# Moving the second step of the first LayerNorm from VectorE to ScalarE and GpSimd in a fused decoder layer

**Profile.** One profiled execution on the slowest core, in us unless ns is written; L12 is line 12 of the kernel. 1 busy time (PEld: TensorE's weight loads), 2 busy tenths in 40 slices (PEclk: granted clock), 3 DMA queues, 4 the chain that ended last, 5 costly groups with the idle time before them and its releaser, 6 DMA issues.

```text
span 1075.0 us, 17345 instructions; the slowest of 8 cores (1058.4 to 1075.0 us)
## 1 busy us (share of the span) xinstructions
PE 986.9 (92%) x5188; PEld 484.0 (45%) x5188; DVE 676.3 (63%) x1087; ACT 346.7 (32%) x652; POOL 320.8 (30%) x266
## 2 busy tenths in 40 slices
PE   4887889879989987799999999999999999999987
PEld 1443434345444433344445445454454464344543
DVE  0287787885767777788854344565443444777875
ACT  1556364443557683322111111111111111233332
POOL 4524553235243222032244001331013000243444
PEclk9999978778999999899999999999999999999999
DMA  9834855747533365476677101643024000233343
GB/s 273 283 85 128 197 151 152 194 120 187 134 114 98 99 177 130 103 174 172 164 184 194 57 1 42 194 121 115 1 59 125 1 1 10 55 103 101 101 108 104
DMA packets 103291, 129.31 MB, mean 120 GB/s; under 512 B 66336, under 2 KB 71840, under 8 KB 103200
## 3 DMA queue, kind: packets, MB, share of 16 engines
q1 hardware_dynamic: 67296, 119.27, 37.9%
q10 hardware_dynamic: 35904, 8.92, 5.0%
HBM read 94.87 MB, written 17.83 MB: 105 GB/s over the span
## 4 chain that ended last, share of the span: by engine, by line
PE 74%; DVE 10%; issue 5%; DMA 4%; ACT 4%; POOL 2%; DVEq 1%; SPq 0%; ACTq 0%; POOLq 0%
PE psb L1647 15%; PE psb L1634 14%; PE psb L1665 14%; PE psb L701 8%; PE psb L692 6%; PE psb L1611 5%; PE psb L1686 5%; DMA R<-wl 2%; PE psb L776 1%; PE psb L1692 1%; DMA R<-xT 1%; DVE LF L1180 1%; PE psb L789 1%; DVE st L1816 1%; DVE SQ L1237 1%
## 5 line engine op out<-in xcount | busy, mean ns | idle before, releaser
L1665 PE MATMUL psb<-wds,actb 128*128 128x512 bf16 x748 | 179.1, 381 | 4.5 <-DVE actb L1880 2.8
L1634 PE MATMUL psb<-hT,wgs 128*128 128x512 bf16 (+2 forms) x880 | 180.1, 348 | 2.9 <-ACT sgt L1763 2.9
L1647 PE MATMUL psb<-hT,wus 128*128 128x512 bf16 (+2 forms) x880 | 181.1, 349 | 0.1
L1880 DVE TENSOR_TENSOR actb<-sgt,psb 128x512 bf16<-128x512 f32 (+2 forms) x110 | 66.7, 606 | 170.1 <-PE psb L1647 158.5
L1891 DVE TENSOR_TENSOR R<-psb,R 128x512 f32<-128x512 f32 x204 | 137.6, 688 | 46.9 <-PE psb L1665 38.0
L1763 ACT ACTIVATE sgt<-psb 128x512 f32<-128x512 f32 (+2 forms) x110 | 58.4, 531 | 327.8 <-PE psb L1634 311.6
L1634 PEld LDWEIGHTS psb<-hT,wgs 128*128 128x128 bf16 x880 | 85.8, 98 | 85.3 <-issue 3.8
L1647 PEld LDWEIGHTS psb<-hT,wus 128*128 128x128 bf16 x880 | 86.5, 98 | 77.7 <-issue 2.8
L1946 POOL TENSOR_TENSOR rs<-t2a,cm 128x1 f32<-128x1 f32 x34 | 43.9, 1291 | 248.1 <-DVE t2a L1821 248.1
L1665 PEld LDWEIGHTS psb<-wds,actb 128*128 128x128 bf16 x748 | 73.1, 98 | 87.2 <-issue 6.6
L701 PE MATMUL psb<-R 128*128 128x512 bf16 x384 | 97.5, 403 | 2.2 <-DVE EB L1236 2.2
(11 more groups left out here) (179 smaller groups left out, 1307.5 us busy)
## 6 DMA issues: line engine op xcount, KB each, us to landing
stage<-wl SPq DMA_DIRECT2D x23, 512.0 KB, 5.2
stage<-wd SPq DMA_DIRECT2D x22, 512.0 KB, 5.2
stage<-wg SPq DMA_DIRECT2D x20, 512.0 KB, 4.9
stage<-wu SPq DMA_DIRECT2D x20, 512.0 KB, 5.5
xsl<-xp SPq DMA_DIRECT2D x16, 512.0 KB, 4.2
yp<-R SPq DMA_DIRECT2D x16, 512.0 KB, 3.2
stage<-xT SPq DMA_DIRECT2D x10, 512.0 KB, 5.1
R<-wl SPq DMA_DIRECT2D x9, 512.0 KB, 8.5
```

Of the source, the lines that this page charges most:

```text
L1634: r = e.matmul(ps[B_G][:, 0:n], lhsT=wgs[G % 2][:, k, hs(c)], rhs=hT[:, k, t0:t0 + n], start=(k == 0), stop=(k == 7))
L1647: r = e.matmul(ps[bank][:, 0:n], lhsT=wus[G % 2][:, k, hs(c)], rhs=hT[:, k, t0:t0 + n], start=(k == 0), stop=(k == 7))
L1665: r = e.matmul(ps[B_D[q]][:], lhsT=actb[(G * NB + b) % 2][:, c, hs(t - BTILES[b][0])], rhs=wds[G % 2][:, c, half(q)], start=(c == 0), stop ...
L1880: e.tensor_tensor(out=actb[(G * NB + b) % 2][:, c, 0:n], in0=sgt[m % 2][:, 0:n], in1=ps[u_bank(G, m)][:, 0:n], op=ALU.mult).then_inc(s["ac ...
```

**Old kernel.**

- median of 3 executions: 1068.88 us
- the profiled execution's own time: 1076.51 us
- span of its slowest core, which the profile shows: 1075.0 us
- TensorE matmul busy: 986.9 us, 92%
- VectorE busy: 676.3 us, 63%
- ScalarE busy: 346.7 us, 32%
- GpSimd busy: 320.8 us, 30%
- the second step of both norms, VectorE, line 1832: 34 times, 50.3 us, mean 1479 ns
- the root, GpSimd, line 1946: 34 times, mean 1291 ns
- the bf16 copy, ScalarE, line 1737: 34 times, mean 1056 ns

**Computes.**

```python
def layer_norm(x, g, b):
    x32 = x.astype(jnp.float32)
    mu = jnp.mean(x32, -1, keepdims=True)
    var = jnp.mean(jnp.square(x32 - mu), -1, keepdims=True)
    return ((x32 - mu) * lax.rsqrt(var + NORM_EPS) * g + b).astype(x.dtype)

def decoder_layer(x, p, pos, ...):
    mix, s_a_new, s_b_new = token_mixer(x, pos, lb, s_a, s_b, w_in, ..., w_out)
    h = layer_norm(DN_ALPHA * x + mix, ln1_g, ln1_b)          # the first norm
    ffn = (jax.nn.silu(h @ w_ffn_gate) * (h @ w_ffn_up)) @ w_ffn_down
    h = layer_norm(DN_ALPHA * h + ffn, ln2_g, ln2_b)
    gate = jax.nn.sigmoid(h @ w_ple_gate + b_ple_gate)
    y = h + gate * (p.astype(h.dtype) @ w_ple_proj)
    return y, s_a_new, s_b_new
```

**Change tried.** For the first norm alone (n below 17) the second step, R = R * root + bias in one VectorE instruction over 128x1024, is taken apart. ScalarE multiplies R by the root (`norm_scale`), and GpSimd adds the bias in two halves of 512 columns (`norm_add`), in place. In ScalarE's list the place that held copy and transpose of tile t now holds the multiplication of tile t and then copy and transpose of tile t - 1. In GpSimd's list the bias sum of tile t - 1 stands behind the root of tile t. VectorE's statistics get one more wait, so that their two-deep buffers are not written before the root has been taken from them.

```diff
+        def norm_scale(e, t):
+            e.wait_ge(s["rs2"], t + 1); e.wait_ge(s["lnc"], t + 1)
+            e.activation(out=R[:, t, :], in_=R[:, t, :], func=AF.Copy, scale=rs2[t % 2][:, 0:1]).then_inc(s["lna"], 1)
+
+        def norm_add(e, t):
+            if t == 0:
+                e.wait_ge(s["bsc"], 1)
+            e.wait_ge(s["lna"], t + 1)
+            e.tensor_tensor(out=R[:, t, half(0)], in0=b_bc[:, half(0)], in1=R[:, t, half(0)], op=ALU.add)
+            e.tensor_tensor(out=R[:, t, half(1)], in0=b_bc[:, half(1)], in1=R[:, t, half(1)], op=ALU.add).then_inc(s["lnr"], 1)
...
         def act_beside(e, u):
             if u in BESIDE[1:]:
                 t = BESIDE.index(u) - 1
-                copy_down(e, t)
-                turn(e, t)
+                norm_scale(e, t)
+                if t:
+                    copy_down(e, t - 1)
+                    turn(e, t - 1)
...
                 silu(0, u // 4, u % 4)
                 if u + K0 - 1 < NT:
-                    copy_down(e, u + K0 - 1)
-                    turn(e, u + K0 - 1)
+                    norm_scale(e, u + K0 - 1)
+                if u + K0 - 2 < NT:
+                    copy_down(e, u + K0 - 2)
+                    turn(e, u + K0 - 2)
...
             e.wait_ge(s["mv"], n + 1)
+            if n >= 2:
+                e.wait_ge(s["rs2"], n - 1)
...
                                    op0=ALU.subtract, op1=ALU.mult).then_inc(s["lnc"], 1)
+            if n < NT:
+                return
             e.wait_ge(s["rs2"], n + 1); e.wait_ge(s["lnc"], n + 1)
...
             for t in range(K0 - 1):
                 root(t)
+                if t:
+                    norm_add(e, t - 1)
...
                 if u + K0 - 1 < NT:
                     root(u + K0 - 1)
+                if u + K0 - 2 < NT:
+                    norm_add(e, u + K0 - 2)
```

More of the change, by code:

```diff
@@ L80 @@
     "d_x0 d_x1 d_gbc d_bbc d_bpg d_p0 d_y0 d_t0 d_t1 "
-    "pe_wo r1 st mv t2 rs2 lnc lnr hb pe_g pe_u sg act pe_dn radd gsc bsc "
+    "pe_wo r1 st mv t2 rs2 lnc lna lnr hb pe_g pe_u sg act pe_dn radd gsc bsc "
     "pTb pe_gt pe_pp bp0 bp gsig gmul y cm").split()
```

**Effect.** The edit cost 0.7% of the run time.

The changed kernel took 1078.14 us (median of 4 executions, 1075.37 to 1079.05) against 1068.54 us for the kernel before on the same chip. The ratio is 1.007, with a 95% interval from 1.0049 to 1.0092: slower by about 7.5 us (0.007 x 1068.54); the two medians themselves lie 9.6 us apart. The median is outside the predicted range of 1064 to 1075 us. One of the four executions of the kernel before took 1223.12 us in the chip's slower state and is not in the ratio. The profiled execution of the changed kernel took 1077.48 us.

The account below looks back on a forecast made before the run. TensorE was taken to set the pace from 450 to 532 us, busy 81.33 of 82 us. The terms +0.5 + 0.5 - 1.7 + 0.5 came close to zero, giving 1069 us, range 1064 to 1075.

Parts of the forecast that it names:

- batch 1: First gate product of batch 1: tile 7's transpose leaves near 478.5 us, lands near 483.5; 0.5 us lost.
- the landing of both late transposes: Transposes of tiles 3 and 7, ahead of batches 0 and 1: each lands in a median of 5.0 us.
- the dense stretch: From 450 to 532 us TensorE sets the pace; ten of 17 steps taken from VectorE, 1.9 us each, buy nothing.
- the handover: Last projection before batch 0 starts 1.3 us earlier; tile 3's later transpose loses that and about 0.5 us more.
- the end of the projections: TensorE's 1.73 us wait for VectorE goes, worth 1.7 us; silu gives about 0.5 us back.
- silu: At the end of the projections, silu stands behind a later copy and gives back about 0.5 us.
- the mixer's tail: VectorE's gain and ScalarE's extra 1.1 us per tile, ahead of copies TensorE waits for, about cancel.
- strongest way to the slower side: Transposes land in 8.5 us at both batch boundaries and ScalarE delays the mixer's tail, some 3 us each: 1076 us.

**Why the prediction was wrong.**

**The outcome's main cause.** The changed kernel is about 7.5 us slower (ratio 1.007, 1.0049 to 1.0092) because the transposes of tiles 3 and 7, the last ones that the first gate products of the first two token batches (batches 0 and 1) need, leave too late. TensorE waits 2.6 to 3.4 us at batch 0 and 0.8 to 4.3 us at batch 1, and on six of the eight cores starts again at a lower granted clock at batch 0, on two at batch 1. With the second step left whole on VectorE, every copy and transpose one place later, and two waits that hold back just these two transposes, the ratio was 1.0073 (1.0047 to 1.0099); the same kernel without the two waits had 1.0009. With tiles 2, 3, 6 and 7 alone put back as before, and 13 tiles still split, it was 1.0009.

**The step that failed.** The prediction counted the landing of both late transposes at 5.0 us, the median of all seventeen, and so 0.5 us of loss at each of the two batches. They took 5.3 to 6.1 and 6.2 to 9.7 us, and the stretches up to these two gate products grew by 2.5 and 3.8 us; the lower clock behind a wait was not in the sum at all.

**Right: what the change saves in the dense stretch.** The prediction held that most of the second steps lie where TensorE sets the pace, so that taking them from VectorE buys nothing there. VectorE's busy time from 450 to 532 us fell from 72.67 to 50.84 us, and where TensorE did not wait it went no faster: from the first gate product of batch 1 to the next one it took 8.63 to 8.64 us before and 8.63 after, on the six cores at full clock.

**Mechanism right, size off: the handover.** The prediction saw that the residual of tile 5 would come 1.3 us earlier and that the transpose of tile 3 would eat this and 0.5 us more. The wait for that residual shrank by 0.9 us (3.12 to 2.26), and the stretch from the mixer's last mean product to the first gate product grew by 2.5 us (12.9 to 15.4). The departure was placed rightly: 3.8 us before TensorE was free (444.45 against 448.24 us on core 7), where the prediction had 3.1. Mis-sized was what follows it. The landing was taken at the median of all seventeen, 5.0 us; this one took 5.3 to 6.1. In the kernel before this same transpose had left 17 to 18 us ahead of the gate product, with the core's DMA engines busy 0.43 to 0.46 of the time, and had landed in 3.0 to 3.1 us on all eight cores. In the changed kernel it left right behind two loads of 512 KB, with the DMA engines busy 0.88 of the time or more. So the late departure went with a longer landing as well, and the median over all seventeen fitted neither case. Behind it TensorE needed another 1.07 us (core 7) of issue before the first matmul, which the sum did not have. In the program eight further waits on the weight casts stand behind the one on the transposes at that product; that these are the 1.07 us is argued and was not tried.

**Mechanism right, size off: batch 1.** The prediction had tile 7's transpose leave 23.1 us after the first gate product, land 5.0 us later and cost 0.5 us. It left at 22.1 to 25.1 us, as forecast, but landed 6.2 to 9.7 us later, and the stretch from batch 0's first gate product to batch 1's grew by 3.8 us (27.8 to 31.6). On the mean of the eight cores 2.2 us of this are the wait for the transpose, against the 0.5 forecast, and 1.5 us the slower products behind the wait at batch 0 (8.5 us for the first unit and not 7.0).

**Missing from the sum: the clock.** Behind the wait of 3.06 us at batch 0 on core 7 the granted clock was 0.59 over 7 us, and 0.78 behind the wait of 2.76 us at batch 1. TensorE is busy all through both windows, so that on this core they cost about 0.41 x 7 = 2.9 and 0.22 x 7 = 1.5 us. Without such waits the kernel before shows 1.00 in the like windows on all eight cores. In the changed kernel two of the eight cores kept the full clock behind batch 0, and six behind batch 1. The Trainium skill ("TensorE: Matmul & The Clock Gate", What's actually happening) says that the engine's clock is gated to half or full rate by how busy it has been, with activity lifting the throttle; the 0.59 and 0.78 behind waits, between the levels of 1.2 and 2.4 GHz as averages of both, agree.

In the profiled execution the clock lost behind batch 0 did not come on top of the wait at batch 1. The two cores that kept the full clock there waited longer for tile 7 (4.3 and 3.4 us), and their whole stretch was 32.1 and 31.2 us, against 30.3 to 33.4 on the six others. Where nothing was late at batch 1 it did come on top: with tiles 6 and 7 put back the same stretch was 27.6 us on the two cores with full clock and 29.1 to 30.5 on the others.

**Right in sign, undersized: the end of the projections.** The wait of 1.73 us for VectorE went, as forecast. No more than that was to be won, less 0.5 us for silu; unit 11 shrank by 2.1 us on most cores (7.4 to 5.3) and the silu wait did not show. From the first gate product of batch 1 to that of batch 3 the kernel took 62.7 us (62.3 on the six cores with full clock there), against 64.3 before. The split gives this by itself, as the kernel with four tiles put back and no wait for a transpose shows (62.6 us). But the split is not needed for it: the kernel with whole second steps and two transposes held back has 62.6 us too, against 64.0 without the holds.

**Right: the mixer's tail.** It was forecast to cancel. It grew by 0.4 us on average (39.9 to 40.3), though one wait for ScalarE's copy grew from 0.5 or 0.9 to 1.7 us.

**The sum.** Forecast were +0.5 + 0.5 - 1.7 + 0.5, near zero. Measured over the same stretches, by means over the cores, are +0.4 + 2.5 + 3.8 - 1.6 = +5.1 us; on the slowest core of each run 176.0 against 170.2, +5.8. The interval of the timed ratio is 5.2 to 9.8 us, so that 1.7 to 2.4 us of its 7.5 are not traced to a stage, and more by the medians, which are 9.6 us apart. The prediction's own strongest way to the slower side, both transposes landing in 8.5 us, is near to what happened at batch 1, and it was given too little weight. It was also added up too low: three times some 3 us on 1069 are 1078 us, and not the 1076 that it names. That this meets the measured 1078.14 is luck, as the mixer's tail, one of the three, cost 0.4 us.

**A rival that did not hold.** That the copies stand one place later is no cause by itself: with the place changed and the second step left whole the ratio was 1.0009 (0.9998 to 1.0019), with no wait for a transpose. In that kernel the late copy finds all it needs done, and the transpose of tile 7 leaves at 17.5 to 17.7 us and not at 22.1 to 25.1. In the change the copy stands behind a multiplication that waits for the next tile's root or first step, and then waits for 2 x 1.27 us of GpSimd sums behind that same root. One step that VectorE did in 1.28 to 1.89 us became a chain of steps on ScalarE and GpSimd. On the sums the Trainium skill ("GPSIMD Engine Reference", Engine selection) calls two-input elementwise work about twice as slow on GpSimd as on VectorE; the 1.27 us for 512 columns against VectorE's 1.28 us for 1024, in the second step as it was (its median), agree. In the stretch from 450 to 532 us that step took 1.83 us on average, so that there the two sums took 1.4 times as long.

**What to carry to other kernels.**

When an engine's list is made to run one tile behind, the item moved is late by what stands in front of it in the list, and by what that waits for, and not by the place. Look for the tiles whose data open a batch, and count their slack with the landing time of a transfer that leaves beside the same loads, and not with a median over all: here 5 us was assumed, and 5.3 to 9.7 was paid. A wait of TensorE in a dense stretch costs its own length and here cost up to 2.9 us more in clock behind it, unless the next late transfer hid that. And taking load off an engine that was 89% busy beside one that was 99% busy won nothing here.

**What the runs showed that was not expected.**

- A transpose of the same 128x1024 bf16 tile took from 3.0 to 10.9 us to land within one stretch of the kernel. Tile 7's took 4.7 to 6.3 us before, 6.2 to 9.7 in the changed kernel, 5.7 to 8.0 with the place alone changed, and 9.0 to 9.5 or 6.4 to 6.5 on different cores of one execution with the order of copy and multiplication turned round. Tile 3's took 3.0 to 3.1 us in every kernel where it left with the DMA engines under half busy, and 5.3 to 8.7 us where it left beside loads of 512 KB with them 0.85 busy or more. That the loads are the cause was not tried, and what makes 6 us or 9 of it stays open.
- Two kernels with quite different work, one with 17 tiles split and one with none, had nearly the same ratio (1.0070 and 1.0073). They share two late transposes. That the ratios agree so closely is partly luck: the mean waits were 3.1 and 2.2 us at the two batches in the one, and 4.4 and 0.5 in the other.
- A gain can be made by a loss upstream: the 1.7 us that TensorE waited for VectorE at the end of the projections fell to 0.6 us or less, in a kernel that differs only by two waits upstream.
